# Eight-core diffusion layer: input projections put into named bank pairs, with the modulations, the last conv and the spatial-gate products moved in the orders of three engines

## The edit

The strict turn is replaced by a table of bank pairs by name (A 0-1, B 2-3, G 4-5, H 6-7); y, u and v now also use the pairs of the gates, and the modulations use bank 4. The orders of PE, ACT and DVE are changed, and the ring's order with them.

```diff
-SGU0 = 0
-MODBANK = {1: 2, 2: 2, 3: 0}
+MODG = 4
+A, B, G, H = 0, 2, 4, 6
+PBANK = {("xr", 2, "hi"): A, ("xr", 2, "lo"): B, ("xr", 3, "hi"): A, ("xr", 3, "lo"): B, ("y", 0): G, ("y", 1): H, ("y", 2): A,
+         ("y", 3): B, ("u", 0): A, ("u", 1): H, ("u", 2): G, ("u", 3): B, ("v", 2): A, ("v", 3): H, ("v", 0): B, ("v", 1): A}
...
-    wseq = [wada_d[u] for u in range(8)] + [win_d[0], win_d[1]] + [wada_d[u] for u in range(8, 12)]
-    wseq += [win_d[2], win_d[3], win_d[4]] + [wada_d[u] for u in range(12, 16)] + [win_d[5], win_d[6], win_d[7]]
+    wseq = [wada_d[u] for u in range(8)] + [win_d[0], win_d[1], win_d[2], win_d[3]] + [wada_d[u] for u in range(8, 12)]
+    wseq += [win_d[4], win_d[5]] + [wada_d[u] for u in range(12, 16)] + [win_d[6], win_d[7]]
...
PE:
         xr2(3, 0)
-        mods(1)
-        gate(1, 0)
         proj("y", p_y, 0)
         proj("y", p_y, 1)
+        gate(1, 0)
         gate(1, 1)
         proj("y", p_y, 2)
         gate(1, 2)
         proj("y", p_y, 3)
+        mods(1)
         proj("u", p_u, 0)
-        mods(2)
-        gate(2, 0)
         proj("u", p_u, 1)
         proj("u", p_u, 2)
+        gate(2, 0)
+        proj("u", p_u, 3)
         gate(2, 1)
-        proj("u", p_u, 3)
         gate(2, 2)
+        mods(2)
         vproj(2)
-        mods(3)
+        vproj(3)
         gate(3, 0)
-        vproj(3)
         vproj(0)
         gate(3, 1)
         vproj(1)
         gate(3, 2)
+        mods(3)
...
ACT:
         exps(0)
         sqrts(0)
+        y(0)
+        y(1)
+        tanh(1, 0, "r")
+        tanh(1, 0, "i")
...
-        xr_hi(3, rot())
-        xr_lo(3)
-        rot()
-        y(0)
-        tanh(1, 0, "r")
-        tanh(1, 0, "i")
-        y(1)
+        xr_hi(3, PBANK["xr", 3, "hi"])
         tanh(1, 1, "r")
         tanh(1, 1, "i")
-        y(2)
+        xr_lo(3)
         tanh(1, 2, "r")
         tanh(1, 2, "i")
+        y(2)
+        exps(1)
+        sqrts(1)
         y(3)
         uu(0)
-        rot()
-        exps(1)
-        sqrts(1)
         uu(1)
+        uu(2)
         tanh(2, 0, "r")
         tanh(2, 0, "i")
-        uu(2)
         tanh(2, 1, "r")
         tanh(2, 1, "i")
-        uu(3)
         tanh(2, 2, "r")
         tanh(2, 2, "i")
-        v(2)
-        rot()
         exps(2)
         sqrts(2)
+        uu(3)
+        v(2)
         v(3)
...
DVE:
-        mod(1, MODBANK[1])
         for c in range(4):
             for u in range(3):
                 scan(c, u)
+                if c == 3 and u < 2:
+                    sgu(u + 2)
             gated(c)
             if c == 0:
                 conv(3, 0)
+                mod(1, MODG)
+            if c == 1:
                 conv(3, 1)
             if c < 3:
                 ix(c + 1)
-                if c == 2:
-                    sgu(0)
                 for u in range(3 if c + 1 >= SQDVE else 0):
                     asq(c + 1, u)
-                    if c == 2 and u < 2:
-                        sgu(u + 1)
-            if c < 2:
-                mod(c + 2, MODBANK[c + 2])
+            if c == 1:
+                mod(2, MODG)
             if c == 2:
-                sgu(3)
-                dve.wait_ge(*v_mod.at((3, 1)))
-                scale(w2, 32, "norm2")
+                sgu(0)
+                sgu(1)
+                mod(3, MODG)
+        scale(w2, 32, "norm2")
         normed()
```

More of the change, by code:

```diff
@@ L370, in pool_program @@
         load(5)
-        use(1)
+        use(3)
         for u in range(4):
             use(1)
-        use(3, 4)
+        use(2, 5)
         for u in range(4):
             use(1)
-        use(3, 4)
+        use(2, 4)
         for u in range(4):
@@ L494, in xr_h @@
             ins.then_inc(*p_xr.up((0, "h")))
[L496 to L501, removed]
         held = {}
@@ L519, in xr2 @@
         def xr2(m, half):
-            b = rot()
+            b = PBANK["xr", m, "hi" if half else "lo"]
             xr(m, 2 * half + 1, b + 1)
@@ L524, in mods @@
         def mods(i):
-            b = rot()
-            bank(b, (v_mod, (i, 1)))
+            bank(MODG, (v_mod, (i, 1)))
             for u in range(*MODS[i]):
-                mod(u, b)
+                mod(u, MODG)
         def gate(c, u):
@@ L544, in proj @@
             li, s = held[name]
-            b = rot()
+            b = PBANK[name, m]
             bank2(b, (a_gelu, (name, m)))
@@ L556, in vproj @@
                 held["v"] = (take(), take())
-            b = rot()
+            b = PBANK["v", q]
             bank2(b, (a_gelu, ("v", q)))
@@ L571, in sgu @@
         def sgu(g):
-            b = rot()
+            b = A if g % 2 == 0 else B
             bank2(b, (v_os, g))
@@ L633, in tensor_program @@
         xr(1, 0, 0)
-        nslot[0] = 1
         xr2(2, 1)
@@ L917, in rstd @@
             act.activation(out=out if to is None else to, in_=out, func=AF.Exp, scale=-0.5).then_inc(*a_rstd.up(key))
[L919 to L923, removed]
         def evac(m, key, src, srcs):
@@ L947, in xr_lo @@
         def xr_lo(m):
-            b = rot()
             act.wait_ge(*p_xr.at((m, 0)))
             act.wait_ge(*p_xr.at((m, 1)))
-            evac(m, 1, slice(0, W), wide(b))
+            evac(m, 1, slice(0, W), wide(PBANK["xr", m, "lo"]))
         def tanh(c, u, kind):
@@ L982, in gelu @@
         def gelu(name, sg, m, dst):
-            b = rot()
             act.wait_ge(*sg.at(m))
-            act.activation(out=dst, in_=wide(b), func=AF.Gelu_apprx_tanh).then_inc(*a_gelu.up((name, m)))
+            act.activation(out=dst, in_=wide(PBANK[name, m]), func=AF.Gelu_apprx_tanh).then_inc(*a_gelu.up((name, m)))
         def sq_s():
@@ L1043, in scalar_program @@
         xr_one(1, 0, 0)
-        nslot[0] = 1
         act.wait_ge(*v_conv.at((0, "lo", "far")))
-        xr_hi(2, rot())
+        xr_hi(2, PBANK["xr", 2, "hi"])
         tanh(0, 1, "r")
@@ L1377, in sgu @@
             dve.wait_ge(*a_gelu.at(("u", g)))
-            b = 2 * ((g + SGU0) % 2)
+            b = A if g % 2 == 0 else B
             dve.tensor_tensor(out=gu[:, g, :], in0=wide(b), in1=gu[:, g, :], op=ALU.mult).then_inc(*v_os.up(g))
```

## What the kernel has to compute

```python
h = rms_norm(x, norm1) * (1 + sc1) + sh1            # sh1, sc1, g1, ...: modulations, silu(c) @ w_ada + b_ada
xr, yr, u, v = split(h @ w_in)                      # four parts of 512 channels (4 chunks of 128 each)
xc = dw_conv(xr)                                    # width 4
for each direction:                                 # RG-LRU
    r, i = sigmoid(xc @ w_a + b_a), sigmoid(xc @ w_x + b_x)      # blocks of 64
    a = exp(-8 * r * softplus(-lam))
    h_t = a_t * h_(t-1) + sqrt(1 - a_t**2) * (i * xc)_t
o_lru = gelu(yr) * (hf + hb)
s = per 128-token chunk and group: w_s @ gelu(v) + b_s           # spatial gate
o_sgu = gelu(u) * s
x = x + g1 * (concat(rms_norm(o_lru), rms_norm(o_sgu)) @ w_out)
x = x + g2 * conv_ffn(rms_norm(x, norm2) * (1 + sc2) + sh2)      # up, conv, silu gate, down
```

## Where the time went without the edit

| | before |
|---|---|
| device time, median of 3 runs (lowest to highest) | 746.1 us (742.28 to 814.92) |
| the profiled execution: its time, its span | 742.27 us, 740.5 us |
| spans of the cores; mean granted clock | 736.7 to 740.5 us; 0.915 to 0.936 |
| busy share PE / DVE / ACT / POOL | 83% / 64% / 56% / 20% |
| chain that ended last, by engine | PE 51%, DVE 19%, ACT 12%, issue 10%, DMA 6% |

### Its profile

One profiled execution on the slowest core, in us unless ns is written; L12 is line 12 of the kernel. 1 busy time (PEld: TensorE's weight loads), 2 busy tenths in 40 slices (PEclk: granted clock), 3 DMA queues, 4 the chain that ended last, 5 costly groups with the idle time before them and its releaser, 6 DMA issues.

```text
span 740.5 us, 9547 instructions; the slowest of 8 cores (736.7 to 740.5 us)
## 1 busy us (share of the span) xinstructions
PE 615.1 (83%) x3100; PEld 276.3 (37%) x3100; DVE 471.3 (64%) x547; ACT 411.0 (56%) x509; POOL 149.5 (20%) x181
## 2 busy tenths in 40 slices
PE   0457776957749879999977989999999999999993
PEld 0122233426304324444432434445544444344441
DVE  1256977867996548959979859940133347789213
ACT  1447686779773568756595695223233367666311
POOL 2001001010100100322233210211101027975302
PEclk9967886979658979999999999999999999999997
DMA  8997815581594604883333343799637655999923
GB/s 179 227 215 175 131 18 85 99 142 30 125 196 191 110 7 84 117 154 70 58 58 57 58 72 60 174 159 169 120 74 115 113 97 92 210 188 178 164 40 113
DMA packets 23334, 87.45 MB, mean 118 GB/s; under 512 B 2805, under 2 KB 3061, under 8 KB 22264
## 3 DMA queue, kind: packets, MB, share of 16 engines
q0 software_dynamic: 18720, 63.58, 52.9%
q1 hardware_dynamic: 4568, 23.27, 9.4%
HBM read 144.11 MB, written 6.30 MB: 203 GB/s over the span
## 4 chain that ended last, share of the span: by engine, by line
PE 51%; DVE 19%; ACT 12%; issue 10%; DMA 6%; DVEq 1%; POOL 0%; ACTq 0%; POOLq 0%
PE psum_all L752 15%; PE psum_all L801 11%; DMA sb_wring<-wada 6%; PE psum_all L897 5%; PE psum_all L883 3%; DVE ft_p L1666 3%; PE psum_all L684 3%; PE psum_all L549 3%; PE psum_all L739 2%; PE psum_all L514 2%; DVE ft_p L1669 2%; PE psum_all L860 2%; DVE ft L1605 2%; ACT ft L1216 2%; DVE x L1421 1%
## 5 line engine op out<-in xcount | busy, mean ns | idle before, releaser
L752 PE MATMUL psum_all<-h,sb_wring 128*128 128x512 bf16 x768 | 178.2, 389 | 16.3 <-DVE ft L1608 9.8
L752 PEld LDWEIGHTS psum_all<-h,sb_wring 128*128 128x128 bf16 x768 | 75.4, 99 | 115.5 <-issue 33.3
L1605 DVE SCALAR_TENSOR_TENSOR ft<-psum_all,sb_pp,ft 128x1008 f32<-128x1008 f32 x48 | 60.6, 1263 | 30.0 <-ACT ft L1216 29.8
L1216 ACT ACTIVATE ft<-psum_all,sb_pp 128x1024 f32<-128x1024 f32 x48 | 57.1, 1196 | 37.6 <-PE psum_all L752 37.5
L1608 DVE SCALAR_TENSOR_TENSOR ft<-psum_all,sb_pp,ft 128x1008 f32<-128x1008 f32 x48 | 60.9, 1268 | 5.0
L801 PE MATMUL psum_all<-hid,sb_wring 128*128 128x512 bf16 x264 | 58.8, 379 | 0.9 <-DVE hid L1595 0.9
L465 PE MATMUL psum_all<-sb_csil,sb_wring 128*128 128x2 bf16 x384 | 11.9, 164 | 41.7 <-DMA sb_wring<-wada 19.8
L1666 DVE SCALAR_TENSOR_TENSOR ft_p<-psum_all,sb_pp,ft_p 128x510 f32<-128x510 f32 x48 | 35.7, 744 | 16.2 <-ACT ft_p L1277 16.2
L883 PE MATMUL psum_all<-h_p,sb_wring 128*128 128x512 bf16 x192 | 42.6, 379 | 1.4 <-DVE ft_p L1669 1.4
L356 POOL DMA_DIRECT2D sb_wring<-wup x36 | 20.0, 558 | 117.0 <-PE psum_all L684 51.8
L883 PE MATMUL psum_all<-h_p,wring 128*128 128x512 bf16 x192 | 42.2, 379 | 1.6 <-DVE ft_p L1669 1.6
(11 more groups left out here) (195 smaller groups left out, 1063.4 us busy)
## 6 DMA issues: line engine op xcount, KB each, us to landing
sb_wring<-wup POOLq DMA_DIRECT2D x36, 512.0 KB, 6.7
sb_wring<-wada POOLq DMA_DIRECT2D x24, 512.0 KB, 14.1
x<-xs SPq DMA_DIRECT2D x4, 2048.0 KB, 18.4
sb_wring<-wdn POOLq DMA_DIRECT2D x20, 384.0 KB, 11.3
sb_wring<-win POOLq DMA_DIRECT2D x13, 512.0 KB, 6.8
wring<-wup POOLq DMA_DIRECT2D x12, 512.0 KB, 9.2
wring<-wdn POOLq DMA_DIRECT2D x12, 384.0 KB, 14.1
xres<-xs SPq DMA_DIRECT2D x4, 1024.0 KB, 17.3
```

Of the source, the lines that this page charges most:

```text
L752: ins = pe.matmul(ps[:, b + t, :], lhsT=wcol(s, k, h), rhs=h2[:, k, cols(t)], start=k == 0, stop=k == 7)
L1216: act.activation(out=ft[:, o, h, :], in_=wide(b), func=AF.Identity, bias=pp[:, pcols("fb", fc)], scale=pp[:, pcols("fw", 48 + fc)]).then_i ...
L1605: dve.scalar_tensor_tensor(out=sv[:, :, 1:64], in0=pv[:, :, 0:63], scalar=pp[:, pcols("fw", fc)], in1=sv[:, :, 1:64], op0=ALU.mult, op1=AL ...
```

## On the chip

The edit saved 1.2% of the run time.

The changed kernel took 734.03 us (median; 733.76 lowest) against 744.19 us before (741.99 lowest), a ratio of 0.9878 with a 95% interval of 0.9838 to 0.9919: faster by 1.2%, by 6 to 12 us. The profiled executions are 8.3 us apart (742.27 and 733.94 us). Executions in which the cores of one die were disturbed (a lower granted clock and a longer span) are left out of every ratio, one here of each kernel, and in the last two experiments, where cores 4 to 7 were so in every execution, only cores 0 to 3 are compared.

A forecast was written before the change was run, and what follows sets the result against it. Between about 115 and 218 us DVE was taken to set the pace, with 15.8 us of waits. Keeping 3.0 us left about 13 us of gain: 746.1 - 13 = 733 us, range 727 to 742.

The forecast's parts named there:

- The first scans start about 3.9 us sooner: DVE ahead of chunk 0's scans: no wait for the modulation, since `mod(1)` follows half a conv; about 3.9 us earlier.
- With y 0 and y 1 ready, the exps of chunk 1 start some 13 us sooner: ACT in chunk 1: PE fills its 9.52 us hole with y 0 and y 1, so exps start some 13 us sooner.
- 1.5 us of wait is kept before chunk 1's scans: DVE ahead of chunk 1's scans: 1.5 us of the 15.8 us idle time was expected to remain.
- 1.5 us is kept, spread over tanh waits in chunks 2 and 3: DVE in chunks 2 and 3: 1.5 us of the 15.8 us idle time was expected to remain as tanh waits.
- the old waits: DVE's four waits before the norms: 3.94 us for modulation, 7.02 for roots, 3.68 and 1.15 for exps and roots; 15.8 together.
- Half the conv after chunk 1 covers the wait for chunk 2, and the squares feed chunk 3's roots: DVE: half the conv after chunk 1's scans covers chunk 2's wait; squares ahead of gate products feed ACT's chunk 3 roots.
- It ends slower if the shared pairs turn into new serial waits: Chunks 1 to 3: gates wait for gelus, PE for `mod`; two 7.54 us stalls make about 761 us; slower, chance 0.05.
- The work after the recurrence shifts as a block: Work after the recurrence: it moves earlier as a whole, with nothing allowed for it in the sum.

The follow-up runs named there:

- the last two experiments: Changed kernel with y 2, then instead v 0 and v 1, summed over half their input channels: median spans 727.2 and 727.8 us against 738.2 before.

## Afterwards

### Why the prediction was right, and where its sum was too large

**The main cause of the gain is that ACT's chain of tanh, exps and roots comes sooner, and it is kept only because u and v have bank pairs of their own.** Chunk 1's scans wait for that chain, and its exps start 11.2 us sooner (medians of the eight cores, counted from the end of chunk 2's conv): 6.3 us because the last tanh of chunk 1 ends sooner, now that y 0 and y 1 fill PE's hole of 9.52 us and ACT, which stood 7.16 us for y 0, finds both ready, and 4.9 us because ACT reads out y 3 and u 0 behind the roots and not ahead of the exps. No run put one of these two back alone, so what each is worth at the end is not shown. That the pairs keep the gain is shown: with only u and v put back into two pairs in turn, and everything else as changed, chunk 1's scans came as early as in the changed kernel, but the kernel took 741.55 us, against 741.74 us for the kernel before on the same chip. PE then stood 8.98 us for the read-out of y 3 while ACT took exps and roots, and ACT stood 5.21 us for u straight after. DVE's orders add nothing: with them put back to the old ones the gain stayed (734.33 us), and put into the kernel before alone they took it to 743.79 us.

The Trainium skill's page "Perfetto Trace Analysis" (Optimization Strategy) says that a gap which keeps coming back on the engine that should be saturated can mean too little SBUF or PSUM for the next tile. This trace agrees: PE's 9.52 and 7.54 us holes in the kernel before each ended when ACT had read out a bank pair, and ahead of the gates of chunks 1 and 2 its longest waits are now 2.95 and 4.82 us.

The forecast was 733 us (727 to 742) and the kernel took 734.03. The direction was right, and so was the mechanism as far as it went: it named y 0 and y 1 in the gates' pairs, and not ACT's order or the pairs of u and v. The sum behind it was too large.

- *The first scans start about 3.9 us sooner.* Right: 4.16 us after the conv before, at once after.
- *With y 0 and y 1 ready, the exps of chunk 1 start some 13 us sooner.* Nearly in size: on the slowest cores they began 29.7 us after the end of chunk 2's conv before (144.38 against 114.64) and 18.6 us after it now (132.32 against 113.72), 11.1 us sooner. But some 4.9 us of it come from ACT's new order, which the prediction did not count.
- *1.5 us of wait is kept before chunk 1's scans.* Too small: 3.75 to 4.21 us. Part of it is y 2, which PE does ahead of the last gate in 4.93 to 6.31 us (granted clock 0.60 on the slowest core; y 3 took 3.62 us at 1.00); with y 2 cut to half its sum 2.89 to 3.06 us of the wait were left. The rest was not taken apart.
- *1.5 us is kept, spread over tanh waits in chunks 2 and 3.* This is the term that was sized worst. Chunk 3 alone now waits 1.80 to 3.13 us for a tanh and 1.33 us for an exp, where it had no such wait before, and the lead falls from 10.6 us at chunk 2's scans to 6.4 us at the norms. I had treated the old waits as a list to be struck out, and not followed ACT through chunk 3, where v 0 and v 1 stand one by one between the gates. With these two cut to half their sum, chunk 2's scans to chunk 3's took 23.2 to 24.9 us on four cores, instead of 26.4 to 27.8.
- *Half the conv after chunk 1 covers the wait for chunk 2, and the squares feed chunk 3's roots.* True as rows (3.68 and 1.15 us became 0.58), worthless as a gain: put back where it was, the conv half fills chunk 1's wait instead.
- *It ends slower if the shared pairs turn into new serial waits.* The waits came, without that end: PE stands 2.95 and 4.82 us for gelus ahead of the first gates of chunks 1 and 2, and ACT 4.21 us for a gate behind u 3, but DVE is busy with the conv half meanwhile and waits 0.27 to 0.79 us ahead of chunk 2's scans.
- *The work after the recurrence shifts as a block.* Right: 6.4 us at the norms, 7.8 us at the end (medians of the eight cores).

So DVE's waits gave 6.4 us by the norms, not 13. That the number still came so close is partly luck, and lies in its base: 746.1 us was the median of three runs, of which the lowest was 742.28; with one run more it was 744.19, and on another chip 741.74. From 742.28 the same sum gives about 729 us.

### What to carry to other kernels

When an engine's idle time is a list of waits, strike out one and follow the engine that ended it to its next wait; the sum of the list is a bound and not a forecast (15.8 us here, of which 6.4 came). Independent work that is moved from one hole to another gains nothing while a slower chain (here ACT's exps and roots) sets both ends. Where a producer is to run ahead of a reader that also does long work of its own, each block needs banks that are free in that stretch: here the new orders were worth nothing without them. And when weights come through a ring, a moved consumer moves its loads too: the first modulation moved alone made the kernel 7.9 us slower (749.62 against 741.74 us), and PE stood 2.52 to 3.31 us for each of four late loads.

### What the hardware showed

The same 16 products of 128x512 took 5.89 us for y 2 and 3.62 us for y 3 seven microseconds later. The stretches of the changed kernel (columns: us, busy time and count of PE, weight loads, DVE, ACT and POOL, then granted clock, DMA share and GB/s):

```profile
107.00:113.00 6.00, 6.00 (x29) 2.54 (x27) 5.48 (x5) 5.97 (x7) 0.28 (x1) 1.00 0.51 87
...
116.00:121.50 5.50, 3.94 (x8) 0.55 (x8) 4.90 (x4) 5.06 (x6) 0.00 (x0) 0.50 0.40 80
121.50:127.40 5.90, 5.86 (x17) 2.20 (x18) 5.52 (x5) 3.81 (x4) 0.00 (x0) 0.60 0.00 0
127.40:131.00 3.60, 3.60 (x19) 1.62 (x17) 3.39 (x4) 3.03 (x3) 0.00 (x0) 1.00 0.00 0
```

PE was at the full clock (1.00, 2.4 GHz) through y 0 and y 1, then had no work but two gate pairs; from 116 us the granted clock was 0.50, its lower level of 1.2 GHz, and from 127.4 us, at the end of y 2, it was 1.00 again. Work that is done early thus leaves a hole behind it, and the next projection on the path pays for the hole. Here the price moved more than it grew: in the kernel before y 0 and y 1 stood behind the 9.52 us hole and took 8.91 us together (7.74 to 9.06 on the eight cores), and now take 7.07. The Trainium skill's page "TensorE: Matmul & The Clock Gate" (Part 1) says that the low clock is the resting state and that activity lifts it; these rows agree.
